# Moving modulation parts, gate rows and first norms in a kernel of three layers

### What is the reference?

```python
h = rms_norm(x, pre_mix_norm)
mix = hybrid_mixer(h, ...)            # LRU, gated linear attention (GLA), block attention
x = x + rms_norm(mix @ w_out, post_mix_norm)
x = x + rms_norm(swiglu(rms_norm(x, pre_ffn_norm)), post_ffn_norm)
c_act = silu(c)
for l in range(2):
    sh1, sc1, g1, sh2, sc2, g2 = split(c_act @ w_ada[l] + b_ada[l], 6)
    h = x * (1 + sc1) + sh1
    y = short_conv_mixer(h) if l == 0 else forgetting_attention(h, k, v)   # k, v from x, with their own shift and scale
    x = layer_norm(ALPHA * x + g1 * y)
    x = layer_norm(ALPHA * x + g2 * swiglu(x * (1 + sc2) + sh2))
```

### What does the change do?

Four things are changed.

- Parts 0 to 2 are done in the mixer, in place 1; their loads and steps are written between the mixer's steps. The first and second feed-forward have 18 parts instead of 20 (their last turns lose two), the attention 8 instead of 7, the convolution the same five. In the attention each part stands one place further apart.
- A gate is turned on VectorE: behind the last part of its chunk, `turn_gate` copies the 8 columns into a 32-wide block (a piece of the GLA mask, which nobody reads by then) and transposes blocks of 32x32. POOL's `gate_row` stores four pieces of 8 partitions by 32 numbers. The third row is stored behind the load of the attention's first part and behind the causal mask's steps.
- VectorE makes the norm of block 1 ahead of `take` of block 0, TensorE turns both blocks first, and ScalarE makes the high part of gqk ahead of its first `take`.
- The lru_g slot: ScalarE makes its high part ahead of copying lru_x, VectorE its low part behind the convolution taps.

```diff
-ADA_AT = {FFN0: 0, CONV: 20, FFN1: 25, "fox": 45, FFN2: 52}
-ADA_TURNS = {FFN0: 20, FFN1: 20, FFN2: 4}
-SCALES = (1, 4, 7, 9, 12)
+ADA_AT = {"mix": 0, FFN0: 3, CONV: 21, FFN1: 26, "fox": 44, FFN2: 52}
+ADA_TURNS = {FFN0: 18, FFN1: 18, FFN2: 4}
+SCALES, GATES = (1, 4, 7, 9, 12), (2, 5, 10, 13)
...
-        lent = ADA_AT["fox"] <= q < ADA_AT[FFN2]
+        lent = q < ADA_AT[FFN0] or ADA_AT["fox"] <= q < ADA_AT[FFN2]
...
+        self.gate_cols, self.gate_turned = self.gla_mask[:, 0:32], self.gla_mask[:, 32:64]
...
         turn(MIX, c.scr[tb], tb)
+    for tb in range(NT):
         narrow_half(0, 4, xs_a, tb, MIX)
...
+    high(at["gqk"])
     take(MIX, 0)
-    high(at["gqk"])
     take(MIX, 1)
...
     act.activation(c.ee, c.ee, ACT.Ln, bias=1.0).then_inc(sig("gla_softplus"), 1)
+    high(at["lru_g"])
     act.wait_ge(sig("xpad_ok"), 1)
     copy_out("lru_x", c.xpad[:, :, 3:])
-    high(at["lru_g"])
...
+    def turn_gate(n):
+
+        dve.wait_ge(sig("mods"), GATES[n] + 1)
+        if n:
+            dve.wait_ge(sig("gate_row_stored"), 64 * n)
+        else:
+            step(dve.memset(c.gate_cols, 0.0))
+        step(dve.tensor_copy(c.gate_cols[:, 0:KB], c.chunk(GATES[n])[0]))
+        dve.transpose(c.gate_turned, c.gate_cols).then_inc(sig("gate_turned"), 1)
...
+            if chunk in GATES:
+                turn_gate(GATES.index(chunk))
...
         hidden(turn_)
-        next_ada()
         hidden_low(turn_)
         turn_ = TURNS - 1
...
         gate_sum(turn_)
-        next_ada()
         low(at[f"down{n}.{turn_ - 1}"])
...
+    dve.wait_ge(sig("x_squares1"), 1)
+    first_norm(1)
     take(MIX, 0)
     low(at["gqk"])
-    dve.wait_ge(sig("x_squares1"), 1)
-    first_norm(1)
     take(MIX, 1)
...
-    low(at["lru_g"])
     dve.wait_ge(sig("gla_softplus"), 1)
...
     conv_taps(c.xc, c.xpad, 4, ...).then_inc(sig("lru_conv"), 1)
+    low(at["lru_g"])
     low(at["g_out"])
...
     low(at["mq1"])
+    dve.wait_ge(sig("c_act_ok"), 1)
+    ada_step(0)
...
     low(at["w_out0"])
+    ada_step(1)
     low(at["w_out256"])
     dve.wait_ge(sig("probs_copied"), 4)
     logits(c.probs, c.soft, 1, moba_logits(1))
+    ada_step(2)
     divide(c.probs, c.soft, 1)
...
     low(at["q1"])
+    q = ADA_AT["fox"]
+    ada_step(q)
     f_sum("k0", FOX_BANK["k0"], c.kT[:, 0:2, :])
...
     low(at["fo2"])
+    ada_step(q + 6)
+    weighed_low(c.xs_a, 6, "fox3")
     low(at["fo3"])
-    weighed_low(c.xs_a, 6, "fox3")
-    ada_step(q + 5)
-    ada_step(q + 6)
+    ada_step(q + 7)
...
-        pool.wait_ge(sig("mods"), chunk + 1)
-        with nc.allow_non_contiguous_dma(reason="columns to a row"):
-            pool.dma_start(t["gate_rows"][n].rearrange("(k p) -> p k", p=P), c.chunk(chunk)[0]).then_inc(sig("gate_row_stored"), 16)
-        pool.wait_ge(sig("gate_row_stored"), 16 * (n + 1))
+        pool.wait_ge(sig("gate_turned"), n + 1)
+        for q in range(4):
+            pool.dma_start(t["gate_rows"][n].rearrange("(k q p) -> q k p", k=KB, q=4)[q], c.gate_turned[32 * q:32 * q + KB, :]).then_inc(sig("gate_row_stored"), 16)
+        pool.wait_ge(sig("gate_row_stored"), 64 * (n + 1))
...
         pool.dma_start(c.c_row, flat).then_inc(sig("c_landed"), 16)
+    ada_load(0)
     pool.wait_ge(sig("gla_out"), 1)
     pool.wait_ge(sig("lru_y"), 1)
     row_load(2, t["post_mix_norm"][0])
+    ada_load(1)
+    ada_load(2)
...
     ln_rstds(1)
-    gate_row(2, 10)
...
     q = ADA_AT["fox"]
-    for n in range(ADA_AT[FFN2] - q):
+    ada_load(q)
+    gate_row(2)
+    for n in range(1, ADA_AT[FFN2] - q):
         ada_load(q + n)
```

More of the change, by code:

```diff
@@ L1660, in fox_divide @@
             made.then_inc(sig("probs_ok"), 1)
-    q = ADA_AT["fox"]
     low(at["k1"])
@@ L1665, in vector_program @@
     residual(1, 3)
-    ada_step(q)
+    ada_step(q + 1)
     low(at["k2"])
@@ L1672, in vector_program @@
     f_sum("k1", FOX_BANK["k1"], c.kT[:, 2:4, :])
-    ada_step(q + 1)
+    ada_step(q + 2)
     f_sum("k2", FOX_BANK["k2"], c.kT[:, 4:6, :])
     low(at["q2"])
-    ada_step(q + 2)
+    ada_step(q + 3)
     f_sum("k3", FOX_BANK["k3"], c.kT[:, 6:8, :])
@@ L1681, in vector_program @@
     low(at["q3"])
-    ada_step(q + 3)
+    ada_step(q + 4)
     q_sum(2)
@@ L1687, in vector_program @@
     fox_divide(2)
-    ada_step(q + 4)
+    ada_step(q + 5)
     low(at["fo1"])
@@ L1765, in ln_rstds, with gate_row @@
             ln_rstd(tb, 6 + 2 * stage + tb + 1)
-    def gate_row(n, chunk):
-        pool.wait_ge(sig("mods"), chunk + 1)
-        with nc.allow_non_contiguous_dma(reason="columns to a row"):
-            pool.dma_start(t["gate_rows"][n].rearrange("(k p) -> p k", p=P), c.chunk(chunk)[0]).then_inc(sig("gate_row_stored"), 16)
-        pool.wait_ge(sig("gate_row_stored"), 16 * (n + 1))
+    def gate_row(n):
+        pool.wait_ge(sig("gate_turned"), n + 1)
+        for q in range(4):
+            pool.dma_start(t["gate_rows"][n].rearrange("(k q p) -> q k p", k=KB, q=4)[q], c.gate_turned[32 * q:32 * q + KB, :]).then_inc(sig("gate_row_stored"), 16)
+        pool.wait_ge(sig("gate_row_stored"), 64 * (n + 1))
         if n:
@@ L1818, in gpsimd_program @@
     feed_forward(0)
-    gate_row(0, 2)
+    gate_row(0)
     rms_rstd(0, 5, 0)
@@ L1831, in gpsimd_program @@
     ln_rstds(0)
-    gate_row(1, 5)
+    gate_row(1)
     feed_forward(1)
@@ L1850, in gpsimd_program @@
     feed_forward(2)
-    gate_row(3, 13)
+    gate_row(3)
     pool.wait_ge(sig("residual"), 12)
```

### What does the profiler show before the change?

The page is one execution under the profiler, slowest core; times in us unless marked ns, Lnnn a source line. Parts: engine busy times, 40 slices in busy tenths (PEclk is TensorE's granted clock), DMA queues, the critical chain, the costliest instruction groups (busy, mean ns, idle before and its releaser), DMA issues.

```text
span 984.5 us, 12841 instructions
## 1 busy us (share of the span) xinstructions
PE 911.0 (93%) x5152; PEld 781.8 (79%) x5152; DVE 738.2 (75%) x978; ACT 487.0 (49%) x641; POOL 67.9 (7%) x140
## 2 busy tenths in 40 slices
PE   3899988999999899998999999999999599999996
PEld 2799868888887788878788887777877488888885
DVE  4666566978887689976899887878785769665565
ACT  3687545545444545454444445465563445444451
POOL 4000001100000010001000000010000000000000
PEclk9999999999999999998999999999999789999999
DMA  5435547887888787545898877355646466747421
GB/s 205 186 130 174 207 157 276 308 335 301 338 300 177 273 293 263 214 171 205 346 328 313 333 298 291 129 153 195 229 157 240 160 251 183 271 171 256 171 86 43
DMA packets 33163, 224.43 MB, mean 228 GB/s; under 512 B 3840, under 2 KB 4368, under 8 KB 7120
## 3 DMA queue, kind: packets, MB, share of 16 engines
q1 hardware_dynamic: 22208, 155.33, 43.5%
q0 software_dynamic: 10576, 67.92, 19.3%
q10 hardware_dynamic: 320, 0.37, 0.1%
HBM read 222.54 MB, written 1.06 MB: 227 GB/s over the span
## 4 chain that ended last, share of the span: by engine, by line
PE 59%; DVE 18%; DMA 7%; ACT 7%; issue 6%; POOL 2%; SPq 0%; ACTq 0%; DVEq 0%; POOLq 0%
PE ps L383 19%; PE ps L413 17%; PE ps L382 8%; DVE lo L1185 5%; PE ps L435 4%; DMA landing<-in_ada 4%; DVE landing L1239 3%; ACT hi L779 3%; DMA landing<-in_weights 2%; PE ps L399 2%; PE ps L479 1%; PE ps L385 1%; DMA gate_rows<-ada_cols 1%; PE ps L470 1%; DVE work L1274 1%
## 5 line engine op out<-in xcount | busy, mean ns | idle before, releaser
L1185 DVE TENSOR_TENSOR lo<-landing,hi 128x2048 fp32r<-128x2048 f32 x146 | 331.7, 2288 | 61.3 <-ACT hi L779 61.1
L383 PE MATMUL ps<-xs_a,hi 128*128 128x512 f32 x816 | 283.2, 397 | 3.7 <-DVE lo L1185 3.7
L779 ACT ACTIVATE hi<-landing 128x2048 fp32r<-128x2048 f32 x146 | 275.7, 1906 | 11.0 <-DMA landing<-in_weights 9.3
L382 PE MATMUL ps<-xs_a,lo 128*128 128x256 f32 x714 | 199.1, 279 | 0.0
L383 PEld LDWEIGHTS ps<-xs_a,hi 128*128 128x128 f32 x816 | 147.7, 188 | 33.9 <-issue 5.7
L1239 DVE SCALAR_TENSOR_TENSOR landing<-landing,work 128x1024 f32<-128x1024 f32 x112 | 132.4, 1220 | 18.5 <-DMA landing<-in_ada 18.5
L413 PE MATMUL ps<-hi,xs_b 128*128 128x512 f32 x480 | 136.3, 395 | 6.9 <-DVE xs_b L1368 3.4
L382 PEld LDWEIGHTS ps<-xs_a,lo 128*128 128x128 f32 x714 | 134.6, 189 | 4.6
L383 PE MATMUL ps<-xs_b,hi 128*128 128x512 f32 x368 | 127.8, 397 | 1.4 <-DVE lo L1185 1.4
L413 PEld LDWEIGHTS ps<-hi,xs_b 128*128 128x128 f32 x480 | 90.1, 190 | 27.4 <-DVE xs_b L1368 4.3
L382 PE MATMUL ps<-xs_b,lo 128*128 128x256 f32 x322 | 89.8, 279 | 0.0
(11 more groups left out here) (259 smaller groups left out, 1164.0 us busy)
## 6 DMA issues: line engine op xcount, KB each, us to landing
landing<-in_weights SPq DMA_DIRECT2D x146, 1024.0 KB, 5.5
landing<-in_ada POOLq DMA_DIRECT2D x56, 1024.0 KB, 5.1
work<-gate_rows POOLq DMA_DIRECT2D x4, 512.0 KB, 8.3
work<-in_ln_g POOLq DMA_DIRECT2D x4, 512.0 KB, 5.5
work<-in_ln_b POOLq DMA_DIRECT2D x4, 512.0 KB, 8.4
x_res<-in_x SPq DMA_DIRECT2D x2, 512.0 KB, 4.8
work<-in_moba_bias POOLq DMA_DIRECT2D x1, 1024.0 KB, 5.1
out<-x_res SPq DMA_DIRECT2D x4, 256.0 KB, 2.1
```

What stands on the lines that cost most here:

```text
L382: pe.matmul(out[:, 0:S], lo[:, h, w], xs[:, k, 0, :], start=False, stop=False)
L383: last = pe.matmul(out, hi[:, h, w], xs[:, k, :, :].rearrange("p a n -> p (a n)"), start=(k == 0), stop=(k == KB - 1))
L779: act.activation(c.hi[:, n % NHL, :], c.raw[:, place, :], ACT.Copy).then_inc(sig("w_hi"), 1)
L1185: dve.tensor_tensor(c.lo[:, h, :], c.raw[:, place, :], c.hi[:, h, :].bitcast(F32), ALU.subtract).then_inc(sig("w_lo"), 1)
```

### How fast was the old version?

| | |
|---|---|
| median of 3 runs | 988.63 us (987.84 to 988.88) |
| the profiled execution | 985.77 us, of which the span is 984.5 us |
| PE, DVE, ACT, POOL busy | 911.0, 738.2, 487.0, 67.9 us |
| mean granted TensorE clock | 0.975 of full |
| moved from memory | 222.54 MB, 227 GB/s over the span |

### Did it help?

The edit saved 2.9% of the run time.

The changed kernel takes 959.42 us (median of 4 runs, 956.90 to 961.38) against 988.24 for the kernel before: a ratio of 0.9714, 95% interval 0.9678 to 0.975. The forecast was 962.1, which is 0.9732 of 988.63. Two later comparisons, on two chips, gave 0.9772 (0.9729 to 0.9815) and 0.9774 (0.9745 to 0.9803). So the gain is 2.3 to 2.9% by the three ratios, and 1.9 to 3.2% by their intervals; between the medians it is 28.8, 22.2 and 21.8 us, against a forecast of 26.5.

A forecast was written before the change was run, and what follows sets the result against it. Bound: TensorE's idle stretches at the joints between stages and the half clock around them. 9.5 + 4.7 - 0.4 + 1.8 + 1.8 + 9.1 = 26.5 us off 988.63 gives a median of 962.1, range 955.5 to 972.5.

The forecast's parts named there:

- First projection and mixer: Mixer: earlier first projection and reordered lru_g halves remove TensorE's wait for the taps and half clock; gain 9.5 us, bounds 6 to 11.
- cost nothing: Mixer: three modulation parts, 2.4 us of VectorE each, fit its idle stretches at no cost; 7.3 us without that cover.
- absorbed mixer: Rival, chance 0.22: the taps' wait becomes one for low(lru_g), keys or state; mixer gives 4, not 9.5; 967.6 us.
- End of the first feed-forward: Two parts leave the last turns and the gate row is issued earlier, so the weight load is quicker: gain 4.7 us, bounds 3 to 6.
- Convolution: Turning the gate on VectorE, said to have no idle there, delays low(conv_out3): loss 0.4 us, bounds 0 to 1.
- Start of the second feed-forward: Gate row stored in four pieces takes 4.6 us, not 11.11, so modulation loads arrive in time: gain 1.8 us, bounds 0 to 2.5.
- small store stays slow: Rival, chance 0.12: 128-byte pieces still take 11 us, so the second feed-forward's 1.8 us is lost; 963.9 us.
- more clock: Rival, chance 0.12: other clock drops, after shorter idle stretches, vanish too, 3 to 5 us more gained; 958 us.
- End of the second feed-forward: Parts leave turns 9 and 10, shortening TensorE's idle stretches there: gain 1.8 us, bounds 0.8 to 2.5.
- End of the attention: Spacing parts 50 and 51 starts the last turn 7.9 us earlier, plus 1.2 of half clock: 9.1 us, bounds 6 to 11.5.
- Slower: Rival, chance 0.04: TensorE's clock stays low from the start despite denser work; lasting up to 60 us, it gives 998 us.
- No effect: Rival, chance 0.04: no gain at the joints because other waits stand behind each; 987 to 990 us.

The follow-up runs named there:

- third profile: The changed kernel unaltered, run once more on another chip beside a version meant to be better: 959.37 us, ratio 0.9774.
- better version: Changed kernel with part 0's load late, linear-attention state ahead of the recurrence's scans, two convolution part loads behind the first gate row: 956.88 and 956.59 us.
- first profile: The changed kernel's original profiled execution, no further edit: 956.9 us, span 955.6; median of its measurement 959.42 us.
- third edit: In the better version, two of the convolution's modulation part loads issued behind the first gate row; that whole version took 956.88 us, ratio 0.9741.
- second profile: The changed kernel run again without any edit: 961.76 us, ratio 0.9772; its profiled span was 957.2 us.

### Why was the prediction right, and where it was not?

**The bound.** Idle TensorE at the joints and half clock around it: 21.4 and 7.5 of the 28.9 us. The reading held.

**First projection and mixer: -7.2 for -9.5, and the step that failed is the price of the parts.** lru_x starts at 25.90 (26.8 forecast); the softplus ends at 29.8 and the cumulative sum at 31.4, 0.7 and 1.0 earlier than forecast. The gates start at 39.72, not at 38.4, behind lru_g's weights. With part 0's load late they start at 37.80 and mk0's slot at 63.48, 10.2 earlier than before. So the orders bring what was forecast, and slightly more; the failing step is "cost nothing" for the three parts. It priced VectorE's time, which is indeed hidden, and the part's own margin of 30 us, but not what its transfer does to the weights in flight beside it. The mean DMA share of 0.48 that stood for this was no answer: from 20 to 36 us the share was 0.69 already before, and it is 0.78 now. Two of the prediction's own signs failed with it, the idle row ahead of the gates and the half clock near 40. Neither did the rival "absorbed mixer" name it: it named low(lru_g), keys and state. The state is the next late one, where no half clock hides it: in the third profile of the changed kernel, and with the column-wise store, no half clock follows the gates and g_out starts at 49.5 and 49.6, but TensorE then waits 1.97 and 1.91 us for the state, and mk0 starts at 67.0 and 67.3, no earlier than the 66.3 and 66.5 of the other two. So the late weights reach mk0 by either way, and the half clock behind the gates is not what costs the time. The Trainium skill ("DMA: Bandwidth & Descriptors", Queues, rings and completion order) says that each DMA engine takes turns between the queues that have work, packet by packet. The trace agrees: 11.03 us for 1 MB on SP's queue with three GpSimd loads, 8.3 with two, 4.8 with none (issued at 16.17).

**Half clock in the mixer.** "Without an idle stretch no half clock should follow" held there: none follows the gates in the run with the load late, nor in the better version. Its price of 2.4 us was near: from the gates to g_out it is 12.4 us before and 9.6 without. As a rule for the whole kernel it failed, at 719 (below).

**End of the first feed-forward: right, -4.8 for -4.7.** Both causes are shown, and each alone removes the slow load's damage: the earlier place with the old store, or the pieces in the old place. With the pieces in the old place the parts cost 1.6.

**Convolution: +0.2 and -0.5 for +0.4.** The reading "VectorE has no idle there" was wrong: VectorE waits for the first part's load. Its row there before, in the first profile and in the second, then TensorE's row near the stage's end before and in the first profile:

```profile
358.91 1.23 DVE L1239 SCALAR_TENSOR_TENSOR landing<-landing,work 128x1024 f32<-128x1024 f32 x1 [2.51 <-DMA landing<-in_ada]
```

```profile
347.37 1.22 DVE L1251 SCALAR_TENSOR_TENSOR landing<-landing,work 128x1024 f32<-128x1024 f32 x1 [2.31 <-DMA landing<-in_ada]
```

```profile
344.79 1.23 DVE L1251 SCALAR_TENSOR_TENSOR landing<-landing,work 128x1024 f32<-128x1024 f32 x1 [1.31 <-DMA landing<-in_ada]
```

```profile
423.99 0.70 PE L413 MATMUL ps<-hi,xs_b 128*128 128x512 f32 x2 [0.19 <-DVE lo L1185]
```

```profile
412.85 0.70 PE L414 MATMUL ps<-hi,xs_b 128*128 128x512 f32 x2 [0.40 <-DVE lo L1187]
```

Where that wait is long, VectorE's delay reaches TensorE through low(conv_out3), as the prediction said, and the turn costs what it takes: its two instructions last 0.17 and 0.21 us, the wait is 0.20 shorter, and the stage 0.16 longer. Where the wait is 1.5 us or less, as in nine of the eleven profiles, TensorE waits for nothing here and the stage is 83.8 with the turn or without it. That is also why the better version's third edit gained nothing. Why the part's load comes earlier in some executions is open.

**Start of the second feed-forward: mis-sized, -4.7 and -3.6 for -1.8.** The store took 5.1 us from first issue to last landing (4.6 forecast), so the rival "small store stays slow" is out. TensorE's idle rows shrank by 2.4 us, of which 0.4 is the norming pass that the sum lacked. The rest, 2.3 and 1.2 us, goes with the half clock there, also missing from the sum: 6.8 us before, none in the first profile, 3.4 in the second (and 3.4 or 6.8 in the others). That is the rival "more clock" at a joint that it hadn't named.

**End of the second feed-forward: right in kind, -2.3 for -1.8**, all by the parts.

**Start of the attention: 0 forecast, -1.0 found.** "TensorE has no idle row there" overlooked rows of 0.71, 0.50 and 0.40 us; the last two are gone. Of the gain 0.3 is VectorE's norming pass there, 1.22 us beside the old store's issue and 0.92 since. The runs with the column-wise store, with the parts back and with the old attention end all have the gain (39.3 for 40.3 from the first value slot on), so it is none of these edits alone. What is common to them is the third row's place behind a part's load, which no run took away. Before, a weight load issued 3.7 us behind that store took 14.09 us, and ScalarE waited 2.74 us for it. This points at the store's place, but the cause is not shown and stays open.

**End of the attention: right, -9.7 for -9.1 in the first profile**, with 1.85 us left where about 3 was foreseen. That it fits so well is partly luck: in eight of the eleven profiles of changed kernels 10 us of half clock ahead of it, which nothing in the trace of before announced, take 2.7 us of that back, and with the new order the joint then gives 7.0, nearer to the lower bound of 6.

**The rivals.** "Slower" is out: the first projection's 16 matmuls took 3.50 us after 3.71, and its matmuls follow each other at 0.12 us from 23.6 us on before and from 19.5 on now. "No effect" is out. That the sum came true is in part luck, since errors of both signs cancel. In the first profile the mixer brings 2.3 us less than forecast and the second feed-forward's start 2.9 more; in the second profile the mixer and the attention's end bring 2.0 and 2.1 less, the second feed-forward's start, the attention's start and the convolution 1.8, 1.0 and 0.9 more.

### What carries over to other kernels?

A transfer that is moved costs what it takes from the transfers beside it: before calling it hidden, list the loads in flight at its issue and who waits for them, rather than taking the stage's mean DMA share. A stage's bound is the engine without idle rows in that stage; time saved on another engine is worth only its share of the bound's waits, as the convolution showed both ways. A slow store of short runs did no harm at the end of the first feed-forward once it stood where the loads behind it had slack: there moving it alone was enough, and reshaping it alone brought two thirds.

### What was not expected of the hardware?

- Executions of one kernel with the same joints differ in where the granted clock is 0.50. The stretch of 10.2 us near 719 stands in eight of eleven profiles, behind an idle row of 1.1 us and with TensorE busy throughout; three have none of it, one of them of the unaltered kernel, whose two others have it. The kernel before had the same row of 1.1 us and no half clock behind it. In the mixer an idle row of 1.91 us had half clock behind it in one profile and one of 1.97 had none in another. What decides it stays open.
- VectorE's 128x1024 norming pass took 1.21 us while GpSimd issued a column-wise store (0.99 us), and 0.81 to 0.92 otherwise, beside GpSimd's issues of other transfers too. 1.21 is near the 1.22 of the passes in the earlier trace rows.
- A store of 4 KB in 4-byte runs took 11.0 us (9.3 to 12.8 in one profile), and a 1 MB load behind it 13.0; four pieces of 1 KB in 128-byte runs took 4.0 each at the median (1.6 to 6.3), and the load among them 7.0.
